# The indexer's keys projected straight in transposed form

## What was changed

The key projection swaps its operands: the 64 weight columns of `ik` become stationary, the 256 tokens move, and the product lands in PSUM as keys x tokens, twice (in the upper and the lower 64 partitions). The copies of `ik2` on ScalarE, the two transposes on TensorE and the copy of `ikT` out of their bank go. Tokens now lie along the free axis, so the norm's factor is needed as a 128 x 256 tile, the same in every partition: VectorE forms mean + eps from the sums in PSUM, GpSimd raises it to the power -0.5, and VectorE multiplies it into the product.

```diff
-        ik2 = sb("ik2", [P, TT, 2, ID])
+        key_rstd = sb("key_rstd", [P, T])
...
 @@ gpsimd
             g.tensor_scalar(half_rstd_x[:, :], rstd[:, TT:TT + 1], 0.5, None, ALU.mult).then_inc(rstd_ready, 1)
+            pool.wait_ge(ssx_step, 1)
+            g.tensor_tensor(key_rstd[:, :], key_rstd[:, :], m_half[:, 0:1].to_broadcast([P, T]), ALU.pow).then_inc(key_rstd_ready, 1)
...
 @@ scalar
-            for t in range(TT):
-                for d in range(2):
-                    s.activation(ik2[:, t, d, :], acc[b][:, t * ID:(t + 1) * ID], ACT.Copy, scale=rstd[:, t:t + 1]).then_inc(small_step, 1)
-            s.activation(small_own[:, :], acc[b][:, TT * ID:TT * ID + SMALL_OWN], ACT.Copy,
-                         scale=rstd[:, TT:TT + 1]).then_inc(acc_out[b], 1)
-            act.wait_ge(acc_out[b], 1)
+            s.activation(small_own[:, :], acc[b][:, T:T + SMALL_OWN], ACT.Copy, scale=rstd[:, TT:TT + 1]).then_inc(small_ready, 1)
+            act.wait_ge(small_ready, 1)
...
-            turned(BS0, S0_IK, ikT[:, :], aux[BS0][:, 0:T])
...
 @@ vector
             dve.wait_ge(filled[BT], T_SS)
+            v.tensor_scalar(key_rstd[:, :], aux[BT][:, 0:T], 1.0 / D, EPS, ALU.mult, ALU.add).then_inc(ssx_step, 1)
...
             v.tensor_tensor(k_gain[:, 3:4], vec[:, V_DQ:V_DQ + 1], vec[:, V_DK:V_DK + 1], ALU.mult).then_inc(gain_ready, 1)
+            b = bank_of("small")
+            dve.wait_ge(chunk_used, END["small"])
+            dve.wait_ge(key_rstd_ready, 1)
+            dve.wait_ge(small_ready, 1)
+            v.tensor_tensor(ikT[:, :], acc[b][:, 0:T], key_rstd[:, :], ALU.mult).then_inc(acc_out[b], 1)
             dve.wait_ge(ng_ready, 1)
...
 @@ tensor
-            for t in range(TT):
-                for kt in range(KD):
-                    if t == 0:
-                        pe.wait_ge(h_ready, kt + 1)
-                    mm.matmul(o[:, t * ID:(t + 1) * ID], hT[:, kt, t * P:(t + 1) * P], w[:, kt * SMALL:kt * SMALL + ID],
+            for kt in range(KD):
+                pe.wait_ge(h_ready, kt + 1)
+                for half in range(2):
+                    mm.matmul(o[half * OWN:(half + 1) * OWN, 0:T], w[:, kt * SMALL:kt * SMALL + ID], hT[:, kt, :],
                               start=(kt == 0), stop=(kt == KD - 1))
...
 @@ index_round
-                pe.wait_ge(drained[BS0], S0_IK)
+                pe.wait_ge(acc_out[bank_of("small")], 1)
...
 @@ during_nq, i == 2
-                    pe.wait_ge(small_step, 2 * TT)
-                    turn(BS0, S0_IK, [ik2[:, t, :, :].rearrange("p a d -> p (a d)") for t in range(TT)])
```

More of the change, by code:

```diff
@@ L102 @@
 T_SS, T_IQ, T_NQ, T_KC, T_KS, T_DQ, T_DK, T_KW, T_ATT, T_Y, T_X = 1, 2, 3, 4, 5, 6, 7, 8, 9, 17, 19
-S0_IK, S0_IDX, S0_ATT = 1, 2, 4
+S0_IDX, S0_ATT = 1, 3
 S1_IDX, S1_ATT = 1, 3
@@ L254, in build @@
             sem(n) for n in ("x_step", "x_picked", "sq_ready", "sq_summed", "ssx_step", "rstd_ready", "h_ready", "own_ready"))
-        mask_step, gain_ready, small_step, ng_ready, gates_step = (
-            sem(n) for n in ("mask_step", "gain_ready", "small_step", "ng_ready", "gates_step"))
+        mask_step, gain_ready, small_ready, key_rstd_ready, ng_ready, gates_step = (
+            sem(n) for n in ("mask_step", "gain_ready", "small_ready", "key_rstd_ready", "ng_ready", "gates_step"))
         iq_ready, scored, masked, topk_step, dsa_step = (
@@ L631, in _ @@
             for n, (scratch, sums, own_one) in enumerate(picks):
-                dve.wait_ge(ssx_step, n + 1)
+                dve.wait_ge(ssx_step, n + 2)
                 v.tensor_tensor_reduce(scratch, sums, own_one, 1.0, 0.0, ALU.mult, ALU.add,
@@ L948, in _ @@
                     at = kt * SMALL + ID + half * SMALL_OWN
-                    e = mm.matmul(o[half * OWN:(half + 1) * OWN, TT * ID:TT * ID + SMALL_OWN], h_own[:, kt, :],
+                    e = mm.matmul(o[half * OWN:(half + 1) * OWN, T:T + SMALL_OWN], h_own[:, kt, :],
                                   w[:, at:at + SMALL_OWN], start=(kt == 0), stop=(kt == KD - 1))
```

## The program it belongs to

```python
h = _rms(x, norm_g[i])                       # 256 tokens x 2048, float32
proj = h @ w_in[i]                           # q, k, v, gates, iq (16 heads x 64), ik (64), iw (16), ...
# the indexer, in _dsa_mixer:
rel = relu(einsum('bqhd,bsd->bqhs', qi, ki) * 64 ** -0.5)
score = einsum('bqhs,bqh->bqs', rel, wi)
score = where(s <= t, score, NEG)
_, idx = lax.top_k(score, 64)                # then softmax attention over these keys
```

## Where the time went without the edit

| what | value |
|---|---|
| median of three runs | 446.36 us (446.34 to 446.96) |
| the profiled execution | 447.05 us; its slowest core has a span of 445.3 us |
| TensorE busy | 380.1 us (85% of the span) |
| VectorE, ScalarE, GpSimd busy | 111.1, 87.4, 18.7 us |
| HBM read | 146.99 MB, 331 GB/s over the span |
| DMA share of the slices | 0.7 in the first, 0.9 or more in the 38 after it, 0.4 in the last |
| chain that ended last, by engine | PE 46%, DMA 39%, DVE 7% |

### One profiled run, no edit

How to read it: one execution, slowest core, us unless ns; L and a number is a source line. 1 busy time by engine, 2 the same in 40 slices (tenths; PEclk the granted TensorE clock), 3 DMA queues, 4 the chain that set the end, 5 groups by cost and what they waited for, 6 DMA issues and landing times.

```text
span 445.3 us, 4620 instructions; the slowest of 8 cores (440.9 to 445.3 us)
## 1 busy us (share of the span) xinstructions
PE 380.1 (85%) x1965; PEld 193.7 (43%) x1965; DVE 111.1 (25%) x231; ACT 87.4 (20%) x151; POOL 18.7 (4%) x49
## 2 busy tenths in 40 slices
PE   0599996999968996769999999999997768877856
PEld 0594333883315862128844863444432213222223
DVE  2924213580004410025214222313110101010101
ACT  2803114302104210123215313213310000000000
POOL 3001000104000010001010001000000000000010
PEclk9999898999898897998899899999999898869999
DMA  7999999999999999999999999999999999999994
GB/s 216 337 340 332 343 330 341 336 350 339 333 340 344 324 344 341 346 333 341 347 339 349 336 346 336 343 333 340 346 336 340 350 330 350 339 344 335 336 330 143
DMA packets 12581, 147.55 MB, mean 331 GB/s; under 512 B 1552, under 2 KB 1936, under 8 KB 3856
## 3 DMA queue, kind: packets, MB, share of 16 engines
q1 hardware_dynamic: 12048, 146.84, 97.4%
q10 hardware_dynamic: 512, 0.42, 0.4%
HBM read 146.99 MB, written 0.26 MB: 331 GB/s over the span
## 4 chain that ended last, share of the span: by engine, by line
PE 46%; DMA 39%; DVE 7%; issue 4%; ACT 4%; POOL 0%; DVEq 0%; ACTq 0%
DMA ring<-in_w_stream 32%; PE acc L887 18%; PE acc L906 7%; PE acc L908 7%; PE acc L907 7%; DMA ring<-in_w_gate 5%; PE acc L942 2%; DMA vec<-in_vec 2%; DVE w_lo L722 2%; PE aux_s L1059 2%; ACT prob L543 1%; DVE x_own L604 1%; ACT w_hi L427 1%; PE acc L922 1%; DVE sq_sum L613 1%
## 5 line engine op out<-in xcount | busy, mean ns | idle before, releaser
L887 PE MATMUL acc<-ring,h_own 128*64 128x512 f32 x576 | 137.9, 623 | 11.2 <-DMA ring<-in_w_stream 11.2
L887 PEld LDWEIGHTS acc<-ring,h_own 128*64 128x64 f32 x576 | 39.6, 142 | 88.9 <-issue 72.0
L906 PE MATMUL acc<-w_hi,hT_hi 128*128 128x512 f32 x128 | 53.9, 421 | 6.3 <-DVE w_lo L722 6.3
L908 PE MATMUL acc<-w_lo,hT_hi 128*128 128x512 f32 x128 | 53.4, 417 | 0.0
L907 PE MATMUL acc<-w_hi,hT_lo 128*128 128x512 f32 x128 | 53.2, 415 | 0.0
L722 DVE TENSOR_TENSOR w_lo<-ring,w_hi 128x2048 fp32r<-128x2048 f32 x16 | 36.6, 2291 | 61.8 <-ACT w_hi L427 61.8
L427 ACT ACTIVATE w_hi<-ring 128x2048 fp32r<-128x2048 f32 x16 | 30.6, 1915 | 60.8 <-DMA ring<-in_w_stream 30.9
L887 PE MATMUL acc<-ring,oT 128*64 128x512 f32 x128 | 33.3, 669 | 10.5 <-DMA ring<-in_w_stream 10.4
L887 PE MATMUL acc<-ring,yT 128*64 128x512 f32 x128 | 33.9, 676 | 8.0 <-DMA ring<-in_w_stream 8.0
L906 PEld LDWEIGHTS acc<-w_hi,hT_hi 128*128 128x128 f32 x128 | 26.2, 205 | 16.2 <-issue 9.7
L908 PEld LDWEIGHTS acc<-w_lo,hT_hi 128*128 128x128 f32 x128 | 26.1, 204 | 5.7
(11 more groups left out here) (192 smaller groups left out, 240.3 us busy)
## 6 DMA issues: line engine op xcount, KB each, us to landing
ring<-in_w_stream SPq DMA_DIRECT2D x63, 2048.0 KB, 25.6
ring<-in_w_gate SPq DMA_DIRECT2D x8, 768.0 KB, 27.1
hT<-in_x_t SPq DMA_DIRECT2D x2, 1024.0 KB, 9.6
ring<-in_w_stream SPq DMA_DIRECT2D x2, 1024.0 KB, 23.5
ring<-in_w_gate SPq DMA_DIRECT2D x3, 512.0 KB, 24.0
ring<-in_w_ple SPq DMA_DIRECT2D x1, 1024.0 KB, 30.8
ring<-in_w_small SPq DMA_DIRECT2D x1, 832.0 KB, 14.3
ring<-in_w_gate SPq DMA_DIRECT2D x2, 256.0 KB, 20.8
```

The source lines that it names most:

```text
L887: e = mm.matmul(o[half * OWN:(half + 1) * OWN, 0:width], src[:, kt, :], w[:, (2 * k + half) * width:(2 * k + half + 1) * width], start=(kt ...
L906: mm.matmul(o[t][:, :], high, w_hi[:, i % HI, cols], start=(kt == 0), stop=False)
L908: e = mm.matmul(o[t][:, :], high, w_lo[:, slot, cols], start=False, stop=(kt == KD - 1))
```

## Expected

The prediction took the transfers to bound the kernel between 60 and 115 us. A 21 us stand of TensorE less 9 us of ring slack left some 12 us: 446.4 + 12 = 458 us, range 446 to 470.

## On the chip

Slower: a run takes 2.4% more time than it did.

The kernel with the change takes 458.64 us (median of four runs, 456.28 to 460.06), the kernel before on the same chip 446.66 us: a ratio of 1.0243, 95% interval 1.0210 to 1.0277. It is slower by 12.0 us by the medians and by 10.9 us by the ratio; the ratio compares fast runs alone and leaves out one of the four (459.30 us), in which one die ran slower, so it is not the quotient of the medians. The profiled execution took 456.28 us, with a span of 454.5 us on core 2; that is 9.2 us above the span of before (445.3).

The account below looks back on a forecast made before the run.

Parts of the forecast that it names:

- The transfers bound the kernel, and what leaves them running costs and gains nothing: Between 60 and 115 us: transfers run without a gap at about 340 GB/s; removed transposes and copies are worth nothing.
- The power takes about 42 us, at 0.16 us a column: New power of 256 elements on GpSimd: about 0.16 us each from short rows, an estimated 42 us.
- The prediction's way to no slowdown: Power on GpSimd at 83 ns an element: about 22 us, TensorE stands 1 us, 446.3 us; within 0.2%, chance 0.2.
- It starts at 40.8 us, so the round of index scores is 21 us late: Power after half_rstd_x ends near 83 us; TensorE gets ikT near 83.7, needed at 62.55, and stands 21 us.
- The ring hides 9 us of it: Weight-chunk ring at nz: chunk 21 used at about 102 us, needed by 111; 9 us slack, some 12 reach the transfers.
- the head of the queue: Transfer queue: chunks 16 and 17 end at 69.93 us; at 6.2 us a pair, chunks 32 and 33 come near 113.
- the forecast's 2 us of lead: Chunks 32 and 33, reached near 113 us, must be issued by 111, allowing 2 us of lead.
- 21 - 9 = 12 us: Whole kernel: 21 us of TensorE's stand less 9 us of ring slack leaves some 12 us, 446.4 + 12 = 458 us.

## Review

### Why the time came out as forecast, and which steps did not

The main cause of the slowdown is the power of a 128 x 256 tile on GpSimd, 41.19 us on the way to the indexer's keys. It makes TensorE stand 11.7 us in front of the index scores; ring slots come back late, and from 94 to 120 us the transfers, which bound this kernel, are idle for 10.7 us. With the power over 4 columns and all else of the change kept, the ratio to the kernel before was 1.0006 (0.9990 to 1.0023), against 1.0243 and, on the same chip, 1.0202 for the change.

- *The transfers bound the kernel, and what leaves them running costs and gains nothing.* Right, within the noise. With the power over 4 columns alone, the swapped projection and the transposes that it saves brought nothing (1.0006). With the power over 128 columns, 20.79 us and done before it was needed, the kernel was level within its interval (1.0028, 0.9995 to 1.0061).
- *The power takes about 42 us, at 0.16 us a column.* Right: 41.19 us, and 20.79 us for 128 columns, which is 159 ns a column. The prediction's way to no slowdown took the 83 ns between the power of three elements and that of four for the rate of long rows; it was none. An addition over 240 columns on GpSimd took 711 ns here, 3 ns a column with all its overhead. The power is some 50 times dearer, so a tile that is cheap to add is not cheap to raise. The Trainium skill, GPSIMD Engine Reference, section 3.1 (Elementwise — side-by-side cycle accounting), puts an elementwise addition at about 2.6 cycles per element and measures 4497 ns for 2048, an estimated 2.2 ns each. The addition here is near that.
- *It starts at 40.8 us, so the round of index scores is 21 us late.* This step failed. The power started at 32.26 us and the round was 11.6 us late. The forecast kept the times of before for everything ahead of the power, and took no account of the swapped projection finishing sooner. The 64 key matmul instructions took 10.0 us in place of 14.2, the 64 behind them 2.1 in place of 3.6, and the 8 for the sums of squares 2.4 in place of 3.6. The last two groups are unchanged, and the rows don't show why they ran faster: the granted clock was 1.00 in the kernel before and no higher in the kernel after. The other 1.4 us are the start of the projection (14.60 us in place of 15.95), which differs between the cores of one run by up to 2 us and is not the change's doing. On core 7, where the projection began at 15.95 and 15.88 us, the power started at 33.21 us, still 7 us ahead of 40.31, where the instruction in front of it ended in the kernel before. With the same power put into the kernel before, its old projection and transposes kept and nothing swapped, the power started at 41.38 us, the round was 20.7 us late, as forecast, and the kernel took 1.0414 of the time before (1.0366 to 1.0461).
- *The ring hides 9 us of it.* This step failed as well; the term was too large, and it was set against the wrong lateness. The ring is 12 slots of weight chunks, and the slot that mattered is taken by the transfer that waits for the first chunk of the block `nz`. That transfer was issued 16.0 us late, at 118.14 us in place of 102.16, and the end came 9.2 us late, which leaves some 7 us that the ring hid. The lateness had grown on the way, from 11.6 us at the round to 13.7 at the block `kc` and 15.6 at `nz`, growth for which the forecast had no term. With the late power in the kernel before, the same transfer was 25.7 us late and about 18.5 us reached the end, again some 7 us. So of the lateness at the round itself only some 2 us were hidden: 11.6 - 9.2 with the change, 20.7 - 18.5 there.
- *Where the growth came from.* By the rows it goes with TensorE's clock. After its stand TensorE ran the first round in 2.00 us at a granted clock of 0.50 (1.2 GHz), where the kernel before took 1.11 us at 1.00 (2.4 GHz). The whole of `kc` took 27.8 us at a mean of 0.77, before 25.9 us at 0.87. On the two cores whose clock came back to 1.00 in `kc` (cores 4 and 5), the lateness grew by 1.2 and 0.8 us from the round to `nz`, on the other six by 3.8 to 6.0 us. No run changed the clock alone, so this is a reading of rows and not a test.
- *Where the 9 us came from.* The forecast put the head of the queue where the last landing was seen, and had it reach the transfer that waits for `nz` (chunks 32 and 33) near 113 us. Counted by bytes, the 35.9 MB ahead of them (inputs 4.4, fifteen pairs of 2.1) had been moved in the kernel before by about 110 us (62 us at 315 GB/s, 32 at 341, the rest at 337). By the same count chunks 16 and 17 had been moved by about 66.8 us, and they landed at 69.93. So a pair lands when part of the next has already moved. With the forecast's 2 us of lead the slack there was nearer 6 us (110 - 2 - 102); this is an estimate from rows.

The sum was 21 - 9 = 12 us. The rows of the profiled execution have 11.6 us at the round and 9.2 us at the end; the median of the four runs is 12.0 us above the kernel before, the ratio of 1.0243 makes 10.9 us, and on the second chip the medians were 9.5 us apart. The lateness was forecast 9.4 us too high, and what is taken off it 6.6 us too high (9 in place of 2.4). The mechanism was right, but the time of 458 us was met by luck: two errors went opposite ways, and it isn't evidence for either term.

What stays open: the profiled execution was the shortest of the four (456.28 us), so its rows account for 9.2 us and not for the 2 to 4 us by which the others exceed it. What the clock contributes was read from rows and not tested on its own. VectorE and TensorE both waited for the power in every run that was slower, so the runs don't tell apart what each wait costs. The same power on VectorE was not timed.

### What to carry to other kernels

Before a small per-row factor is turned into a tile along the free axis, price the operation that makes it by the row of the same operation on the same engine, per column: here three columns cost 0.9 us and 256 cost 41 us. A stand of an engine that gives ring slots back is free only up to the ring's slack. Take that slack at the tightest later slot and by bytes moved, not from the last landing, and allow for lateness that grows on the way there, as it did here from 11.6 to 15.6 us. And when a change reorders the work in front of a new cost, move the start of that cost too.

### What the runs showed of the hardware

The power on GpSimd is linear in the columns from 4 on: 1.07 us for 4, 20.79 for 128, 41.19 for 256, and for 128 and 256 columns the same within 0.1 us in every run and on every core.

The granted clock differed between cores of one die. Stretch of 94 to 120 us of the kernel after, cores 4 to 7 in order. Columns: stretch, its length, busy time (and instructions) of PE, PEld, DVE, ACT, POOL, granted clock, DMA share, GB/s.

```profile
94.00:120.00 26.00, 26.00 (x121) 17.71 (x121) 13.61 (x30) 6.68 (x7) 1.41 (x3) 1.00 0.75 257
...
94.00:120.00 26.00, 26.00 (x122) 17.20 (x122) 12.96 (x29) 6.26 (x7) 2.55 (x4) 1.00 0.82 290
...
94.00:120.00 26.00, 26.00 (x102) 19.42 (x102) 12.96 (x29) 5.58 (x5) 0.00 (x0) 0.81 0.55 201
...
94.00:120.00 26.00, 26.00 (x102) 19.69 (x103) 13.44 (x30) 5.59 (x5) 0.00 (x0) 0.81 0.59 208
```

Cores 4 and 5 kept 1.00, and their transfers were idle for 4.7 to 6.5 us; cores 6 and 7, like 0 to 3, had 0.81, and the six lost 8.6 to 11.7 us. When the change was run again on another chip, the cores at 0.95 to 1.00 lost 6.0 to 8.1 us and those at 0.88 or 0.89 lost 8.6 to 11.4 us. So a lower clock in `kc` goes with a longer gap, and the slowest core sets the time; that the clock causes it was not tested alone. By itself it opens no gap: with the power over 128 columns the slowest core had 0.81 in this stretch too, and its transfers ran at a share of 0.99. The Trainium skill, TensorE: Matmul & The Clock Gate, section Seeing it yourself, tells of a peak-current limiter that takes a whole die to 13/16 (0.81) of the clock. The value agrees with the 0.81 here; that it takes a whole die does not, since two cores of this die stayed at 1.00 while the other two were at 0.81.
